# Hybrid decoder step on one core: norms by root and reciprocal per chunk, a longer conv ring, pooling on four tiles

## The chip, the cores and the metric

The kernel runs on one core of one Trainium2 chip. The metric is the device time of one execution in microseconds (us); lower is better. The engines are PE (TensorE matmul), ACT (ScalarE), DVE (VectorE), POOL (GpSimd) and SP (SyncE, which issues most of the DMAs here). Each runs its own instruction list in order, and the lists meet only at semaphores.

## The reference, cut to what matters

Two layers of an autoregressive trunk run over 576 tokens: 512 of a prompt and 8 sequences of 8 new tokens. Each layer is

```
h = rmsnorm(x, norm_g)
proj = h @ w_in                      # (576, 1024) @ (1024, 7200), fp32
lru: u = causal_conv(lru_x); out_lru = (rg_lru(u) * silu(lru_z)) @ w_lru_out
nsa: q = rope(rmsnorm(nsa_q)) ; k = rope(rmsnorm(k))     # 8 heads of 64
     o_nsa = gates . (compressed + selected + window attention)   # paged cache for the 8 sequences
     out_nsa = (o_nsa * silu(nsa_z)) @ w_nsa_out
dn:  qkv = silu(causal_conv(dn_qkv)); dq, dk = l2norm(dq), l2norm(dk)   # 4 heads of 128
     o_dn, S = gated_delta(dq, dk, dv, g, beta, S0)
     out_dn = (rmsnorm(o_dn) * silu(dn_z)) @ w_dn_out
x = x + (mg0*out_lru + mg1*out_nsa + mg2*out_dn) @ w_out
```

with `rmsnorm(x) = x * rsqrt(mean(x*x) + eps) * g` and `l2norm(x) = x * rsqrt(sum(x*x) + eps)`. The compressed keys and values of the cache are means over blocks of 32 tokens.

## The kernel before, in words

**Layout and the dense stream.** Activations lie transposed, channels on the 128 partitions and the 576 tokens along the row. The projections are a list of units (`UNITS`): one unit is 128 output columns of one weight for one half (288) of the tokens, 8 accumulating matmul steps for a projection and 4 for an output projection (`ow`). Each fp32 matmul step shows as two PE instructions in the trace. Units alternate between PSUM banks 0 and 1, so unit u waits until u-2 is evicted (`evicted`), by ACT or by DVE as `UNITS` says. All units come from one generator; `fill(n)` takes n of its steps, and PE's list puts such fills between the steps of the three mixers (`dense` and L827 are the unit matmuls). `take_to` and `take_before` put the evictions into ACT's and DVE's lists: `take_before(name, k)` evicts every unit that PE had finished emitting when it reached the k-th step of that name. Evictions therefore have fixed places in those lists, and an engine that is late with other work evicts late.

**Weights.** SP loads 256 columns of w_in at a time into a ring of two slots (`weights`, L550), and out-projection weights likewise. Slots 19 and 20 are loaded before SP waits for `dn_ok`; after that wait SP issues the cached keys and values of the first two sequences (`cached_keys(0)`, `cached_values(0)`, 16 DMAs each), and only then the weights of slot 21.

**Norms of this kernel.** Every rsqrt is exp(-0.5 ln(.)): ACT squares, PE sums over partitions with a matrix of ones (`ms_ok` steps, two halves into a pair of PSUM banks), ACT takes Ln of each chunk out of PSUM (semaphore `ln_ok`), then one ACT Exp over all chunks gives 1/root (`rstd_ok`), and DVE multiplies. It occurs at four places. (a) Row norm of x, per tile of 128 tokens (`rows_scaled`, L1395 to L1411). (b) dn: 8 chunks of 576 (L1498, L936, L1505, L1507, L1888); PE then needs all eight (`n_ok`, L958). (c) o: 4 chunks (L1561, L1130, L1565, L1568, L2004), then Silu of two gate blocks on ACT (L1571, L1572), then a product on DVE that gives `dn_ok` (L1675 on zs). (d) qk: ACT's 7 squares (L1577) wait for `dn_ok`; then PE L1143, ACT Ln L1581, Exp L1584, DVE L2013 (`nq_y`), then the rotary part: PE multiplies by a swap matrix (L1156), DVE does three operations per chunk. PE's qk loop puts three dense steps behind each chunk, the rotary loop four ahead of each; these are the first units of the merge gates (mg, a Tanh on ACT, L1456) and of the first output projection (ow, evicted by DVE, L1774).

**Conv ring.** The 12 conv channels-of-128 of dn (`dc` units) are evicted by ACT (L1438 to L1441) into a ring of EXTN = 3 column chunks (`dext`); chunk c waits until DVE has convolved chunk c - 3 (`conv_ok`). DVE's list (`mix`, L1738) does three chunks, then the scan of the recurrent mixer, then the other nine.

**Pooling.** For each pair of cached sequences (k2 = 0 to 3 in each layer) PE pools 8 pages of 128 tokens into blocks of 32 (L1276): per page and sequence one matmul with a 32-column stationary and 256 moving columns (keys and values side by side), the two sequences at PSUM partitions 0 and 32. ACT copies the result to `ckv`.

**Start.** SP loads x, then 12 small parameter rows, then the first weights. PE's first step needs the parameter rows.

Of the kernel before, what the change touches and what calls it, by code (L numbers as in the profile page):

```python
# [135 lines left out]
EXTN = 3  # L136
# [143 lines left out]
s_cn s_im s_wc s_m s_mw s_wm s_sm s_p s_pw s_tr s_tb s_ta s_mix s_or s_ot s_z dr_in dh_t  # L280
conv_ok silu_ok dc_ok sp_abs sp_exp gb_ok n_ok s0_in p_z p_y p_g p_e p_x p_s p_d p_k p_b i_w
i_wm i_x i_xm f_mm f_u f_v f_w m_mm u_mm f_m q_w q_s q_n q_oe b_gl b_pe b_so b_vt
b_vn b_vm b_sn dn_ok mg_ok v_chain a_chain small_in sm_in ln_ok xr_in xs_out wo_in st_ok kvo_ok
# [9 lines left out]
    s_tb=4, s_ta=4, s_mix=4, s_or=4, s_ot=4, s_z=8, dr_in=16, dh_t=1, conv_ok=12, silu_ok=5, dc_ok=1, sp_abs=2,  # L293
    sp_exp=3, gb_ok=1, n_ok=8, s0_in=128, p_z=5, p_y=5, p_g=20, p_e=5, p_x=5, p_s=5, p_d=5, p_k=15, p_b=5, i_w=31,
    i_wm=31, i_x=31, i_xm=31, f_mm=5, f_u=4, f_v=4, f_w=5, m_mm=3, u_mm=4, f_m=3, q_w=3, q_s=4, q_n=3, q_oe=4, b_gl=4,
    b_pe=7, b_so=1, b_vt=1, b_vn=1, b_vm=4, b_sn=4, dn_ok=1, mg_ok=32, small_in=96, sm_in=32, ln_ok=19, wo_in=32,
    st_ok=1, kvo_ok=1,)

def hybrid_trunk(nc, dram, out):  # L300

    ctx = ExitStack()
    with ctx:
# [176 lines left out]
        def _(sp):  # L480
# [7 lines left out]
            def parameters(l):  # L488
                def rows(name, k, src):
                    at, n = PAR[name]  # L490
                    sp.dma_start(prow[at + k:at + k + src.shape[0], 0:src.shape[1]], src).then_inc(s["par_in"], 16)

                def vec(name, n):
                    return at_layer(name, l).rearrange("a (j p) -> (a j) p", p=n)

                def mat(name):
                    return at_layer(name, l).rearrange("a w (c p) -> (a w c) p", p=P)

                rows("gain", 0, vec("norm_gain", P))
                rows("lconv", 0, mat("lru_conv_w"))  # L500
                rows("lcb", 0, vec("lru_conv_b", P))
                rows("ba", 0, vec("lru_ba", P))
                rows("bx", 0, vec("lru_bx", P))
                rows("lam", 0, vec("lru_lambda", P))
                rows("dconv", 0, mat("dn_conv_w"))
                rows("on", 0, vec("dn_o_norm", P))
                for half in range(2):
                    at = PAR["qn"][0]
                    sp.dma_start(prow[at:at + 1, half * HD:(half + 1) * HD], vec("nsa_q_norm", HD))\
                        .then_inc(s["par_in"], 16)  # L510
                    at = PAR["kn"][0]
                    sp.dma_start(prow[at:at + 3, half * HD:(half + 1) * HD],
                                 at_layer("nsa_k_norm", l).rearrange("a b d -> (a b) d")).then_inc(s["par_in"], 16)
# [249 lines left out]
        def _(pe):  # L763
# [109 lines left out]
            for l in range(DEPTH):  # L873
# [379 lines left out]
                for k2 in range(DEC_BATCH // 2):  # L1253
# [966 lines left out]
```

## Time and profile before

| | |
|---|---|
| median of 3 runs | 2054.73 us (2052.9 to 2055.84) |
| the profiled execution | 2055.89 us, span 2054.1 us |
| PE busy | 1954.8 us (95% of the span) |
| DVE / ACT / POOL busy | 754.0 / 567.1 / 80.6 us |
| granted TensorE clock, mean | 0.98 |
| chain that ended last | PE 90%, DVE 4%, ACT 4%, issue 1% |

Times in the trace are us from the span's start; 2055.89 - 2054.1 = 1.8 us lie around the span. A timeline row gives start, length, engine and source line, operation, output tile <- input tiles, shape, count, and in brackets the idle time before it with what ended it. PE's idle time is what the change can take away or add to, since PE is busy or waiting along nearly the whole chain.

### The profile page before, as it was taken

What the parts mean: (1) busy time and instruction counts of PE and PEld (TensorE: products, weight loads), DVE (VectorE), ACT (ScalarE), POOL (GpSimd) and SP (SyncE); (2) the same over time, 40 slices, a digit from 0 to 9 for tenths busy, and PEclk for the clock granted to TensorE, in tenths of its full rate; (3) what the DMA queues carried; (4) which work ended last, traced back from release to release, by engine and by line L of the source; (5) the groups of instructions that cost most, each with busy time, mean ns of one, the idle gap of its engine ahead of it and who ended that gap; (6) DMA issues with size and microseconds to landing.
All of it is one profiled execution on the core that took longest, in us unless ns stands there. A gap on an engine that the chain in (4) does not pass through costs nothing.

```text
span 2054.1 us, 28883 instructions
## 1 busy us (share of the span) xinstructions
PE 1954.8 (95%) x11470; PEld 1407.2 (69%) x11470; DVE 754.0 (37%) x1866; ACT 567.1 (28%) x1203; POOL 80.6 (4%) x116
## 2 busy tenths in 40 slices
PE   6999899997999999999999898999979999999999
PEld 5777688885765576777467676888857555777763
DVE  2447342413444434311124563433134453433110
ACT  4131422113346511100321333120152564111000
POOL 0000101001010000000000002010101000000000
PEclk9999999998999999999999999999999999999999
DMA  6212310112411136335032131010233101553401
GB/s 225 90 42 61 87 43 21 42 47 85 133 53 32 32 102 199 111 102 172 1 147 82 41 93 56 22 42 22 67 107 113 32 31 44 163 175 92 155 35 46
DMA packets 182494, 166.78 MB, mean 81 GB/s; under 512 B 48273, under 2 KB 173635, under 8 KB 181847
## 3 DMA queue, kind: packets, MB, share of 16 engines
q1 hardware_dynamic: 178806, 147.93, 24.0%
q0 software_dynamic: 3552, 17.00, 2.2%
q8 instruction: 91, 1.49, 0.3%
q14 instruction: 45, 0.36, 0.1%
HBM read 151.44 MB, written 21.71 MB: 84 GB/s over the span
## 4 chain that ended last, share of the span: by engine, by line
PE 90%; DVE 4%; ACT 4%; issue 1%; DMA 0%; SPq 0%; ACTq 0%; DVEq 0%
PE PS L827 60%; PE PS L767 6%; PE PS L1197 2%; PE PS L1210 2%; PE PS L1006 1%; PE PS L1276 1%; PE PS L1024 1%; PE PS L1026 1%; PE PS L1266 1%; PE PS L1095 1%; PE PS L1143 1%; PE PS L1156 1%; PE PS L936 1%; PE PS L909 1%; PE PS L1117 1%
## 5 line engine op out<-in xcount | busy, mean ns | idle before, releaser
L827 PE MATMUL PS<-hT,ring 128*128 128x288 f32 x3968 | 1077.9, 416 | 29.2 <-ACT arena L1438 8.8
L827 PEld LDWEIGHTS PS<-hT,ring 128*128 128x128 f32 x3968 | 736.5, 193 | 244.0 <-issue 24.4
L827 PE MATMUL PS<-zs,owr 128*128 128x288 f32 x768 | 211.7, 409 | 0.0
L827 PEld LDWEIGHTS PS<-zs,owr 128*128 128x128 f32 x768 | 141.5, 190 | 40.5 <-issue 4.6
L767 PE MATMUL PS<-con,arena 128*128 128x128 f32 (+5 forms) x934 | 143.6, 278 | 16.4 <-DMA arena<-in_nsa_k_norm 13.9
L767 PEld LDWEIGHTS PS<-con,arena 128*128 128x128 f32 (+5 forms) x934 | 107.6, 139 | 74.1 <-issue 44.0
L827 PE MATMUL PS<-arena 128*128 128x512 f32 (+1 forms) x320 | 124.8, 593 | 2.1 <-issue 2.1
L1456 ACT ACTIVATE sg<-PS 128x288 f32<-128x288 f32 x96 | 38.7, 404 | 292.6 <-PE PS L827 292.6
L1778 DVE SCALAR_TENSOR_TENSOR mpr<-sg,PS 128x288 f32<-128x288 f32 x64 | 29.1, 454 | 208.7 <-PE PS L827 206.0
L1738 DVE SCALAR_TENSOR_TENSOR arena<-arena,par 128x512 f32<-128x512 f32 x192 | 99.5, 518 | 6.8
L827 PEld LDWEIGHTS PS<-arena 128*128 128x128 f32 (+1 forms) x320 | 52.7, 179 | 71.1 <-issue 70.9
L2075 DVE CUSTOM_DVE_ANT_0 PS<-PS,con 128x128 f32<-128x128 f32 (+3 forms) x128 | 61.9, 506 | 67.3 <-PE PS L1197 67.3
L1608 ACT ACTIVATE arena<-PS,sm 128x128 f32<-128x128 f32 (+3 forms) x128 | 66.8, 524 | 64.7 <-DVE sm L2075 58.6
L1675 DVE TENSOR_TENSOR arena<-PS,con 128x512 f32<-128x512 f32 (+3 forms) x80 | 50.4, 657 | 63.9 <-PE PS L1006 49.7
L1599 ACT ACTIVATE arena<-arena,sm 128x128 f32<-128x128 f32 (+3 forms) x128 | 64.6, 553 | 31.6 <-DVE sm L1675 31.6
L1681 DVE TENSOR_TENSOR arena<-arena,PS 128x512 f32<-128x512 f32 (+3 forms) x70 | 43.5, 622 | 76.4 <-PE PS L1026 49.5
L1451 ACT ACTIVATE zs<-PS 128x288 f32<-128x288 f32 x32 | 13.1, 410 | 164.3 <-PE PS L827 164.3
L1197 PE MATMUL PS<-arena 64*128 64x128 f32 (+3 forms) x256 | 51.8, 482 | 4.2 <-ACT arena L1608 3.9
L1786 DVE SCALAR_TENSOR_TENSOR arena<-PS,arena 128x512 f32<-128x512 f32 x18 | 12.5, 692 | 112.0 <-PE PS L827 105.3
L1210 PE MATMUL PS<-arena 128*64 128x256 f32 x320 | 52.2, 404 | 1.4 <-DVE zs L1675 1.0
L1026 PE MATMUL PS<-arena 64*64 64x64 f32 (+1 forms) x816 | 51.2, 218 | 0.0
L1024 PE MATMUL PS<-arena 64*64 64x64 f32 (+1 forms) x800 | 51.2, 221 | 0.0
(291 smaller groups left out, 1845.6 us busy)
## 6 DMA issues: line engine op xcount, KB each, us to landing
ring<-in_w_in SPq DMA_DIRECT2D x54, 1024.0 KB, 5.3
arena<-in_cache_nsa_kv SPq DMA_DIRECT2D x128, 192.0 KB, 2.6
ring<-in_w_in SPq DMA_DIRECT2D x32, 256.0 KB, 3.6
arena<-in_state_nsa_win SPq DMA_DIRECT2D x32, 256.0 KB, 3.3
arena<-in_cache_nsa_kv SPq DMA_DIRECT2D x128, 64.0 KB, 1.9
arena<-in_w_out SPq DMA_DIRECT2D x4, 2048.0 KB, 10.4
out_win_sample<-in_state_nsa_win POOLq DMA_DIRECT2D x2, 4032.0 KB, 23.0
arena<-in_x_prompt SPq DMA_DIRECT2D x8, 512.0 KB, 9.6
```

Of the source, the lines that this page charges most:

```text
L767: return nc.tensor.transpose(dst, src, ident[0:src.shape[0], 0:src.shape[0]])
L827: ins = mm(to, w, x, start=start, stop=stop, skip_group_check=True)
L1024: mm(new[0][m], Y[m, h, m], blocks(w[m], sz, 0), start=True, stop=True)
L1026: ins = mm(new[1][m], w[m, m], blocks(Y[m, h], sz, 1), start=True, stop=True)
L1197: mm(PS[:, 4 + g, 0:q0 + P], qk7[m, r, q0:q0 + P], qk7[m, 5 + br, 0:q0 + P], start=True, stop=True).then_inc(s["a_s"], 1)
L1210: ins = mm(PS[g * HD:(g + 1) * HD, 7, rp * 2 * P:(rp + 1) * 2 * P], ktok[:, kb, col:col + HD], pTring[j % 2][:, g * 2 * P:(g + 1) * 2 * P] ...
L1599: A(p, p, ACT.Copy, scale=sm8[:, 7, u % 8:u % 8 + 1]).then_inc(s["a_n"], 1)
L1608: A(pring[slot % PRING][:, 0:width], PS[:, 4 + slot % 2, 0:width], ACT.Exp, scale=-1.0, bias=sm8[:, 0, k:k + 1], accum_out=sm8[:, 1, k:k + ...
L1675: return V.tensor_tensor(dst, a, b, ALU.mult)
L1681: return V.tensor_tensor(dst, a, b, ALU.subtract)
L1738: ins = stt(out=d, in0=e, scalar=w(j), in1=d, op0=ALU.mult, op1=ALU.add)
L2075: V.tensor_tensor_reduce(out=raw, in0=raw, in1=C("causal")[:, 3 * P - q0:4 * P], scale=-1.0, scalar=-NEG, op0=ALU.add, op1=ALU.min, accum_ ...
```

## The change

Ln and Exp give way to ACT Sqrt and a DVE reciprocal, chunk by chunk: (a) Sqrt of each tile's sum on ACT (`rt_ok`), reciprocal of 128x1 on DVE (`row_root`); (b), (c), (d) ACT takes Sqrt of each chunk out of PSUM (`root_ok`), DVE inverts that chunk of 128x576 and multiplies at once. The qk squares stand directly behind the last dn state update (`b_sn`) instead of behind `dn_ok`, the qk roots behind the o roots; the two Silus, and with them DVE's product that gives `dn_ok`, come after the qk roots. EXTN becomes 7. The pooling is done as four 32-column tiles of 128 moving columns (keys of both sequences at partitions 0 and 32, values at 64 and 96). The first layer's parameter rows are issued on ACT's queue. Two row semaphores become one.

```diff
-EXTN = 3
+EXTN = 7
 # PE: root_ok for ln_ok everywhere, same counts
 # PE, pooling
 for k in range(PAGES):
-    for b2 in range(2):
-        ins = mm(PS[32 * b2:32 * b2 + NPB, 5, 0:2 * P], con[:, at:at + NPB], page(b2, k)[:, 0:2 * P], ...
+    for i in range(4):
+        ins = mm(PS[NPB * i:NPB * (i + 1), 5, 0:P], con[:, at:at + NPB],
+                 page(i % 2, k)[:, i // 2 * P:(i // 2 + 1) * P], ...
 # ACT, rows_scaled
 for k in tiles:
     ...
-    ins = link(A(dump[:, 0:xr[k].shape[1]], xr[k], ACT.Square, accum_out=ssq[:, k:k + 1]))
+    link(A(dump[:, 0:xr[k].shape[1]], xr[k], ACT.Square, accum_out=ssq[:, k:k + 1]))
...
-    ins = A(rsd[:, k:k + 1], total, ACT.Ln, bias=C("eps"), scale=1.0 / D_MODEL)
-for k in tiles:
-    ins = A(rsd[:, k:k + 1], rsd[:, k:k + 1], ACT.Exp, scale=-0.5)
+    A(ssq[:, k:k + 1], total, ACT.Sqrt, bias=C("eps"), scale=1.0 / D_MODEL).then_inc(s["rt_ok"], 1)
 for k in tiles:
+    act.wait_ge(s["rstd_ok"], past["rstd_ok"] + k + 1)
...
+parameter_rows(act, 0)
 act.wait_ge(s["con_id"], 16)
 rows_scaled(0, (0, 1, 2))
 # ACT, dn
-    A(halves(dsq[:, n]), pair(4 + 2 * (n % 2)), ACT.Ln, bias=C("eps")).then_inc(s["ln_ok"], 1)
-act.wait_ge(s["ln_ok"], past["ln_ok"] + LN["dn"] + 8)
-A(dsq[:], dsq[:], ACT.Exp, scale=-0.5).then_inc(s["rstd_ok"], 1)
+    A(halves(dsq[:, n]), pair(4 + 2 * (n % 2)), ACT.Sqrt, bias=C("eps")).then_inc(s["root_ok"], 1)
 # ACT, o and qk
 for n in range(DN_H):
     A(dc[:, 4 + n], dc[:, n], ACT.Square).then_inc(s["sq_ok"], 1)
+act.wait_ge(s["pv"], taken(u0 + U_KV, "V"))
+take_before("b_pe", 3 + DN_H)
+act.wait_ge(s["b_sn"], past["b_sn"] + DN_H)
+for n in range(7):
+    A(rs7[:, n], qk7[:, n], ACT.Square).then_inc(s["sq_ok"], 1)
 for n in range(DN_H):
     take_before("ms_ok", MS["o"] + n + 1)
...                                            # Sqrt for Ln; the Exp of dc goes
+for n in range(7):
+    take_before("ms_ok", MS["qk"] + n + 1)
+    act.wait_ge(s["ms_ok"], past["ms_ok"] + MS["qk"] + n + 1)
+    A(halves(rs7[:, n]), pair(4 + 2 * (n % 2)), ACT.Sqrt, bias=C("eps"), scale=1.0 / HD)...
 take_to(u0 + U_MG0)
 act.wait_ge(s["pa"], taken(u0 + U_MG0, "A"))
 A(zs[:, 8:12], zs[:, 8:12], ACT.Silu).then_inc(s["silu_ok"], 1)
 A(zs[:, 4:8], zs[:, 4:8], ACT.Silu).then_inc(s["silu_ok"], 1)
-act.wait_ge(s["dn_ok"], past["dn_ok"] + 1)
...                                            # the old qk squares, Ln and Exp go
 # DVE, dn
-take_before("p_g", 1)
-dve.wait_ge(s["rstd_ok"], past["rstd_ok"] + RS["dn"])
 for n in range(8):
+    take_before("ms_ok", MS["dn"] + n + 1)
+    dve.wait_ge(s["root_ok"], past["root_ok"] + RT["dn"] + n + 1)
+    link(V.reciprocal(dsq[:, n], dsq[:, n]))
     stt(out=dc[:, n], in0=dc[:, n], ..., in1=dsq[:, n], op0=ALU.mult, op1=ALU.mult).then_inc(s["n_ok"], 1)
 # DVE, o and qk
 for n in range(DN_H):
+    take_before("ms_ok", MS["o"] + n + 1)
+    dve.wait_ge(s["root_ok"], past["root_ok"] + RT["o"] + n + 1)
+    link(V.reciprocal(dc[:, 4 + n], dc[:, 4 + n]))
     link(stt(out=dc[:, n], in0=dc[:, n], scalar=prm("on"), in1=dc[:, 4 + n], op0=ALU.mult, op1=ALU.mult))
-dve.wait_ge(s["silu_ok"], past["silu_ok"] + 4)
-mul(zs[:, 8:12], zs[:, 8:12], dc[:, 0:4]).then_inc(s["dn_ok"], 1)
-take_before("ms_ok", MS["qk"] + 7)
-dve.wait_ge(s["rstd_ok"], past["rstd_ok"] + RS["qk"])
 for n in range(7):
+    take_before("ms_ok", MS["qk"] + n + 1)
+    dve.wait_ge(s["root_ok"], past["root_ok"] + RT["qk"] + n + 1)
+    link(V.reciprocal(rs7[:, n], rs7[:, n]))
     stt(out=qk7[:, n], in0=qk7[:, n], scalar=gain, in1=rs7[:, n], ...).then_inc(s["nq_y"], 1)
+take_to(u0 + U_MG0)
+dve.wait_ge(s["silu_ok"], past["silu_ok"] + 4)
+mul(zs[:, 8:12], zs[:, 8:12], dc[:, 0:4]).then_inc(s["dn_ok"], 1)
 for n in range(7):                             # the rotary loop, as before
     take_before("nq_sw", n + 1)
```

`link` makes DVE wait for that instruction's own completion before the next. `row_root(l, k)` waits for `rt_ok` and does `V.reciprocal(rsd[:, k:k + 1], ssq[:, k:k + 1])`.

## Rows read from the trace of the kernel before

**Rows 1.** What PE waited for: engine, line, releaser: us in total, times, longest
```profile
PE PS L1143 <- ACT arena L1577: 22.3, 2, 11.1
PE PS L958 <- DVE arena L1888: 15.6, 2, 7.8
PE PS L767 <- DMA arena<-in_nsa_k_norm: 13.9, 1, 13.9
PE PS L827 <- ACT arena L1438: 8.8, 2, 4.4
```

**Rows 2.** DVE groups by line and shape: busy us, mean ns of one
```profile
L2099 DVE RECIPROCAL sm<-sm 128x8 f32<-128x8 f32 x8 | 1.6, 203 | 0.3
...
L2130 DVE RECIPROCAL sm<-sm 128x1 f32<-128x1 f32 x8 | 1.2, 153 | 0.0
...
L1721 DVE RECIPROCAL spb<-spb 128x20 f32<-128x20 f32 x2 | 0.6, 278 | 0.1
...
L1721 DVE RECIPROCAL spb<-spb 128x4 f32<-128x4 f32 x2 | 0.4, 178 | 0.1
```

**Rows 3.** Timeline of the dn norm, layer 0
```profile
223.84 0.18 DVE L1883 SCALAR_TENSOR_TENSOR g<-spb,dnp 128x20 f32<-128x20 f32 x1
...
242.03 0.74 ACT L1505 ACTIVATE arena<-PS,con 128x576 f32<-128x576 f32 x1 [2.17 <-PE PS L936]
...
245.91 0.46 DVE L1768 COPY arena<-PS 128x288 f32<-128x288 f32 x1 [4.39 <-PE PS L827]
248.16 5.44 DVE L1888 SCALAR_TENSOR_TENSOR arena<-arena 128x576 f32<-128x576 f32 x8 [1.79 <-ACT arena L1507]
...
253.66 0.59 PE L958 MATMUL PS<-g,con 128*128 128x4 f32 x2 [7.78 <-DVE arena L1888]
```

**Rows 4.** Timeline of the o and qk norms, layer 0
```profile
490.54 1.22 DVE L1678 TENSOR_TENSOR arena<-arena,PS 128x1024 f32<-128x1024 f32 x1 [2.83 <-PE PS L1117]
...
504.55 3.38 DVE L2004 SCALAR_TENSOR_TENSOR arena<-arena,par 128x576 f32<-128x576 f32 x4 [12.79 <-ACT arena L1568]
...
508.05 2.56 DVE L1675 TENSOR_TENSOR zs<-zs,arena 128x2304 f32<-128x2304 f32 x1
510.71 4.12 ACT L1577 ACTIVATE arena<-arena 128x576 f32<-128x576 f32 x7 [0.74 <-DVE zs L1675]
...
535.00 0.84 PE L827 MATMUL PS<-hT,ring 128*128 128x288 f32 x2 [3.09 <-ACT sg L1456]
...
543.15 1.13 PE L1156 MATMUL PS<-arena,con 128*128 128x288 f32 x4
```

**Rows 5.** Timeline of ACT at the start
```profile
10.84 1.28 ACT L1403 ACT_TABLE_LOAD   x1
...
14.54 2.19 ACT L1411 ACTIVATE arena<-arena,rsd 128x1024 f32<-128x1024 f32 x2
```

**Rows 6.** Windows: us, busy (count) of PE, PEld, DVE, ACT, POOL, PEclk, DMA, GB/s
```profile
536.00:537.00 1.00, 1.00 (x3) 0.71 (x3) 1.00 (x3) 0.00 (x0) 0.00 (x0) 0.50 0.13 38
```

**Rows 7.** Timeline of SP's queue: one weight slot, one batch of 16 cache DMAs
```profile
587.67 0.37 SPq L550 DMA_DIRECT2D ring<-in_w_in  x1
...
812.95 18.39 SPq L590 DMA_DIRECT2D arena<-in_cache_nsa_kv  x16
```

**Rows 8.** Timeline, layer 0: ACT's wait for DVE in the conv ring
```profile
164.50 0.41 ACT L1438 ACTIVATE arena<-PS 128x288 f32<-128x288 f32 x1 [11.17 <-DVE arena L1738]
```

**Rows 9.** Pieces of the chain in order of time: start, us, what
```profile
164.97 41.70 PE PS L827 x160
...
874.90 97.97 PE PS L827 x404
...
1180.23 40.76 PE PS L827 x160
```

**Rows 10.** Timeline: matmuls with a 32-column stationary, four tiles, then two
```profile
38.96 1.18 PE L827 MATMUL PS<-hT,arena 128*32 128x288 f32 x16
...
759.54 3.65 PE L1276 MATMUL PS<-arena,con 128*32 128x256 f32 x32
```

More of the change, by code:

```diff
@@ L292 @@
     s_sc=4, s_pv=4, s_cm=4, s_ce=4, s_cn=4, s_im=4, s_wc=4, s_m=4, s_mw=4, s_wm=4, s_sm=4, s_p=4, s_pw=4, s_tr=8,
[L293 to L297, printed above, removed]
+    s_tb=4, s_ta=4, s_mix=4, s_or=4, s_ot=4, s_z=8, dh_t=1, conv_ok=12, silu_ok=5, dc_ok=1, sp_abs=2, sp_exp=3,
+    gb_ok=1, n_ok=8, s0_in=128, p_z=5, p_y=5, p_g=20, p_e=5, p_x=5, p_s=5, p_d=5, p_k=15, p_b=5, i_w=31, i_wm=31,
+    i_x=31, i_xm=31, f_mm=5, f_u=4, f_v=4, f_w=5, m_mm=3, u_mm=4, f_m=3, q_w=3, q_s=4, q_n=3, q_oe=4, b_gl=4, b_pe=7,
+    b_so=1, b_vt=1, b_vn=1, b_vm=4, b_sn=4, dn_ok=1, mg_ok=32, small_in=96, sm_in=32, root_ok=19, wo_in=32, st_ok=1,
+    kvo_ok=1,)
 def hybrid_trunk(nc, dram, out):
@@ L474, in hh, with parameter_rows, rows, vec @@
             return ap[:, h * HALF:(h + 1) * HALF]
+        def parameter_rows(queue, l):
+            def rows(name, k, src):
+                at, n = PAR[name]
+                queue.dma_start(prow[at + k:at + k + src.shape[0], 0:src.shape[1]], src).then_inc(s["par_in"], 16)
+            def vec(name, n):
+                return at_layer(name, l).rearrange("a (j p) -> (a j) p", p=n)
+            def mat(name):
+                return at_layer(name, l).rearrange("a w (c p) -> (a w c) p", p=P)
+            rows("gain", 0, vec("norm_gain", P))
+            rows("lconv", 0, mat("lru_conv_w"))
+            rows("lcb", 0, vec("lru_conv_b", P))
+            rows("ba", 0, vec("lru_ba", P))
+            rows("bx", 0, vec("lru_bx", P))
+            rows("lam", 0, vec("lru_lambda", P))
+            rows("dconv", 0, mat("dn_conv_w"))
+            rows("on", 0, vec("dn_o_norm", P))
+            for half in range(2):
+                at = PAR["qn"][0]
+                queue.dma_start(prow[at:at + 1, half * HD:(half + 1) * HD], vec("nsa_q_norm", HD))\
+                    .then_inc(s["par_in"], 16)
+                at = PAR["kn"][0]
+                queue.dma_start(prow[at:at + 3, half * HD:(half + 1) * HD],
+                             at_layer("nsa_k_norm", l).rearrange("a b d -> (a b) d")).then_inc(s["par_in"], 16)
         block = ctx.enter_context(nc.Block())
@@ L486, in _, with small_weights @@
                 sp.dma_start(xr[4][f * T_S:(f + 1) * T_S], x_s[:, f * 512:(f + 1) * 512]).then_inc(s["x_in4"], 16)
[L488 to L513, printed above, removed]
+            def small_weights(l):
                 w_in = at_layer("w_in", l).rearrange("a (j p) c -> p (a j) c", p=P)
@@ L1572, in _ @@
                 A(zs[:, 4:8], zs[:, 4:8], ACT.Silu).then_inc(s["silu_ok"], 1)
-                act.wait_ge(s["pv"], taken(u0 + U_KV, "V"))
-                act.wait_ge(s["dn_ok"], past["dn_ok"] + 1)
-                for n in range(7):
-                    A(rs7[:, n], qk7[:, n], ACT.Square).then_inc(s["sq_ok"], 1)
-                for n in range(7):
-                    take_before("ms_ok", MS["qk"] + n + 1)
-                    act.wait_ge(s["ms_ok"], past["ms_ok"] + MS["qk"] + n + 1)
-                    A(halves(rs7[:, n]), pair(4 + 2 * (n % 2)), ACT.Ln, bias=C("eps"), scale=1.0 / HD)\
-                        .then_inc(s["ln_ok"], 1)
-                act.wait_ge(s["ln_ok"], past["ln_ok"] + LN["qk"] + 7)
-                A(rs7[:], rs7[:], ACT.Exp, scale=-0.5).then_inc(s["rstd_ok"], 1)
                 take_before("nq_sw", 7)
@@ L1707, in turned_rows @@
                             gains.rearrange("p (f c) -> p c f", f=2).unsqueeze(3).to_broadcast([P, 4, 2, n])).then_inc(s["h_ok"], 1)
+            for k in range(3):
+                row_root(0, k)
             parameters(0)
```

71 lines of the change are left out of this document (36 added, 35 removed).

## The prediction

> **What bounds the kernel now.** I read the profile's first part and the chain that ended last: PE is busy for 95% of the span and is 90% of the chain, so only PE's idle time and PE's own work can change the time. The next view is what PE waited for [rows 1]. The reader is to see four waits that this change aims at: before the qk sums (L1143, 11.1 us in each layer), before the delta-rule matmuls (L958, 7.8 us each), at the start (13.9 us once), and on the conv ring (4.4 us each). The timelines around these then show who was late, and in what order each engine's list has its work. All waits of [rows 1] together are 61 us; if all went, the time would be near 1994 us.
>
> **The price that decides: a reciprocal of 128x576.** The trace has no DVE reciprocal wider than 20, but it has four widths [rows 2]: 153 ns for 1 element per partition, 178 for 4, 203 for 8, 278 for 20. From 8 to 20 that is 75 ns for 12 elements, 6.25 ns each; from 4 to 8 again 6.25; from 1 to 4 it is 8.3. It is no cost of DVE in general: eight multiplications of width 576 take 5.44 us, 0.68 each, 1.2 ns an element [rows 3]. The last point lies on the line of the two before it. I take 153 + 575 x 6.25 = 3.75 us. Bounds: some 0.7 us, if a long reciprocal streamed as the multiplication does, and 153 + 575 x 8.3 = 4.9 us with the steepest slope. I take 3.75 because the widest lever, 8 to 20, gives it and a second pair confirms it.
>
> A chunk on DVE is then the reciprocal, its completion (some 0.04 us) and the multiplication: 3.75 + 0.04 + 0.68 = 4.47 us in dn; in o the multiplication is chained too, 3.38 / 4 = 0.85 [rows 4], so 4.64 us; in qk some 4.5 us.
>
> **dn norm.** Removed: ACT's Exp over all chunks and DVE's late multiplications; the last Ln ends at 242.77, DVE's last product at 253.60, PE goes on at 253.66 after 7.78 us of idleness [rows 3]. Added: eight reciprocals on DVE, one behind each root. A Sqrt out of PSUM is taken at the Ln's 0.74 us [rows 3], and its table load falls where the Ln's did. DVE is free at 224.02, when its softplus work ends [rows 3], and the first root is there by then. From there DVE alone sets the end: 8 x 4.47 = 35.8 us, and four evictions of q units stand between the chunks, 0.46 each [rows 3], 1.8 us: 224.0 + 37.6 = 261.6 us. PE's chunks come every 3 us, faster than 4.5, so DVE falls behind; PE then waits for those evictions (a unit needs u-2 gone), but that is hidden, since it waits for `n_ok` anyway. 261.6 against 253.6: +8.0 us in each layer. The stall doesn't go; the reciprocals take the place of the Exp.
>
> **o and qk norms.** Removed from PE's path: the Exp of o, the two Silus and the product (504.55 to 510.6) ahead of the qk squares, and the Exp of qk. The new order: `b_sn` at 491.76; seven squares 4.12 us [rows 4]; two late evictions, 0.8; a table load 1.28 [rows 5]; first root 0.74: 498.7. PE's sums for o and qk then run on from about 497 to 517 with ACT keeping pace, where they ran from 511 before: that far it is a gain. But DVE needs 4 x 4.64 + 7 x 4.5 = 50.1 us from 498.7. Queued behind it: the eviction of the first ow unit, which `take_before` puts ahead of qk chunk 4 (at 498.7 + 18.6 + 18 = 535.3; PE needs it at its 21st dense step, at about 517, and stands still for some 18 us); then, after qk chunk 6 at 549.2, the product for `dn_ok`, 2.56 us [rows 4]; the second ow eviction, at 552.3, which PE's 33rd dense step needs; and the first rotary product, 0.75. The swap matmul of chunk 2 stands behind these and starts at about 553.3. Before, it started at 543.15 [rows 4]. That is +10.1 us, and PE resumes slowly: after its 3.09 us of waiting at 535.00 [rows 4] the granted clock is 0.50, the 1.2 GHz level, with three matmuls in a microsecond [rows 6]; at that rate the swap and its dense steps take up to 1.3 more. I take +11 us in each layer; bounds at this reciprocal +9 and +12.
>
> The Silus cost PE nothing in their new place; they end at about 523 on ACT, long before DVE asks. `dn_ok` moves from 510.6 to about 551.8, and SP's whole queue behind it moves: two batches of 16 DMAs, at most 18.4 us each [rows 7], then the weights of slot 21 at about 589. The ring frees slot 20, so needs slot 21, at 587.67 in the kernel before [rows 7], 11 us later now, at 598.7. Nine microseconds cover issue and landing; if they don't, it costs the difference, some 0 to 5 us a layer. I take nothing.
>
> **Conv ring.** With EXTN = 7 chunk 6 no longer waits for `conv_ok`. Removed: ACT's wait of 11.17 us on DVE [rows 8], which cost PE 4.4 us in each layer [rows 1]. PE also restarted slowly after it: 160 matmuls took 41.70 and 40.76 us where the long dense piece gives 160 x 97.97 / 404 = 38.8 [rows 9]; that is 2.9 and 2.0 us of lower clock. The later chunks hold nobody: the 160 matmuls are one unbroken piece [rows 9], so DVE convolves a chunk in less than PE's 32 x 0.2425 = 7.8 us and catches up. Sum: -(4.4 + 2.9) - (4.4 + 2.0) = -13.7 us. Bounds: -8.8 if the clock is as slow for another reason, -13.7.
>
> **Pooling.** Before: 32 matmuls of 256 columns, two tiles at a time, 3.65 us [rows 10]. At the full rate 288 columns take 97.97 / 404 = 0.2425 us [rows 9], so 32 x 256 columns on two tiles are 3.45 us. After: 64 matmuls of 128 columns. The unit with four 32-column tiles shows that four run at once: 16 matmuls of 288 columns in 1.18 us, 0.074 each against 0.2425 alone [rows 9, 10]. On four tiles 64 x 0.108 / 4 = 1.72 us, and 0.2 for the start as before: 1.92. Gain 1.7 us, eight times: -13.6. Bounds: none, if two tiles stay the rate, and -15. ACT's copy gets shorter, off the path. SP issues two batches of cache DMAs in each pass of some 40 us, 36.8 us at most [rows 7]; with passes of 38.3 us that still fits, with little to spare.
>
> **Start.** Two of the three steps between sum and scaled row go: from 10.84 to 14.54 it was two table loads (1.28 each), Ln and Exp [rows 5]; now one load lies between the first tiles and each reciprocal is 0.15 us. The parameter rows no longer hold PE (13.9 us [rows 1]) since ACT issues them before its first square; twelve issues fill the time that ACT waits for x anyway. I take -2.4 us once; bounds 0 (x arrives no earlier) and -3.7. In the second layer row norms lie beside the output projection and change nothing.
>
> **Sum**, against the profiled 2055.9: 2 x (8.0 + 11) - 13.7 - 13.6 - 2.4 = +8.3 us, so about 2064 for that execution. It lies 1.2 us above the median, so I forecast 2063 us.
>
> **The rivals.** *A long reciprocal streams like a multiplication* (0.75 us). Then DVE's last dn chunk is done by 244.3, before PE's last fill ends at about 245.9, and 7.8 us go; in o and qk PE is held only by the Silus and the Tanh behind the qk roots, until about 525 instead of 535, and 10 go. 2 x (-7.8 - 10) - 29.7 = -65: 1989 us. For it: nothing in the trace is wider than 20. Against it: three widths on one line, eight times the slope it needs. It decides early: with 38 chunks, 19 in each layer at 8 + 11, each 0.1 us less on a reciprocal is 3.8 us, so the sum is nothing at 3.53 us and the time falls below that. 8%. *The steeper slope holds* (8.3 ns, 4.9 us): 38 x 1.17 = 45 us more, 2108 us. 7%. *Four tiles don't pay* at 128 columns, since loads of stationaries or issue bind: -13.6 falls out, 2077 us. The four-tile unit had 288 columns per load. 11%. *The conv ring only moves its wait* to DVE's chunks or to the roots behind it: -13.7 falls out, 2077 us. 4%.
>
> **How the numbers follow.** The forecast has 70%. Its own range, from the bounds of chunk time (38 x 0.15 us either way), ring, start and SP, is 2050 to 2076. With the two rivals at 2077 the range is 2048 to 2082; it leaves out the streaming and the steep reciprocal and a few per cent of tails. About 0.2%, 4 us, is what a measurement of this kernel can tell from no change. Slower by more: most of the forecast (53 of 70), the rivals at 2077 and the steep slope: 75%. Within: 13%. Faster: streaming and the forecast's lower tail, 12%.
>
> **What would show it.** Reciprocals of 128x576 in the DVE groups, at 3.75 us. PE's wait at L958's place longer than 7.8 us, released by DVE; a new PE wait of some 18 us in the merge-gate units, released by DVE's ow eviction, and one before the third swap; no wait of 11 us before the qk sums. No PE wait on ACT's conv evictions. Pooling at 1.9 us. The forecast is wrong if the reciprocal isn't near 3.75 us, or if PE isn't waiting for DVE in these two stages.

## The result and the profile after

| | before | after |
|---|---|---|
| median of 6 runs each, us | 2054.93 (2052.55 to 2056.32) | 2065.6 (2062.99 to 2069.07) |
| ratio, 95% interval | | 1.0063 [1.0052, 1.0074] |
| the profiled execution, its span | 2055.89, 2054.1 | 2069.07, 2067.3 |
| PE busy, us | 1954.8 | 1946.0 |
| span less PE busy (PE idle), us | 99.3 | 121.3 |
| DVE / ACT busy, us | 754.0 / 567.1 | 896.6 / 525.0 |
| granted TensorE clock, mean | 0.98 | 0.974 |

The change makes the kernel slower by 0.6%, about 11 to 13 us, where 2063 us was forecast (2048 to 2082, slower 75%). PE is busy for less time, since pooling got cheaper, and stands idle for 22 us more. The page's chain that ended last names the new owner (before it was PE 90%, DVE 4%, ACT 4%):

```profile
PE 85%; DVE 10%; ACT 3%; issue 1%; DMA 0%; SPq 0%; DVEq 0%; ACTq 0%
```

The price that decided, from DVE's groups (busy us, mean ns of one; in the last field the idle time ahead), beside [rows 2]:

```profile
L1891 DVE RECIPROCAL arena<-arena 128x576 f32<-128x576 f32 x16 | 59.9, 3743 | 0.0
L2013 DVE RECIPROCAL arena<-arena 128x576 f32<-128x576 f32 x14 | 52.5, 3747 | 0.1
...
L2008 DVE RECIPROCAL arena<-arena 128x576 f32<-128x576 f32 x8 | 30.0, 3753 | 13.9 <-ACT arena L1567 13.7
```

All 38 take 3.75 us, to the digit what the line through widths 4, 8 and 20 gave. What PE waited for (us in total, times, longest), to be held against [rows 1]:

```profile
PE PS L830 <- DVE arena L1776: 49.5, 4, 18.2
PE PS L960 <- DVE arena L1892: 17.5, 2, 9.6
PE PS L770 <- DMA arena<-in_nsa_k_norm: 10.1, 1, 10.1
PE PS L830 <- DVE arena L1770: 8.9, 4, 3.2
```

The conv-ring wait (8.8 us) and the wait ahead of the qk sums (22.3 us) are gone, and 49.5 us of waits for DVE's ow eviction (L1776) stand in their place. The wait at the delta-rule matmuls has grown a little: 7.9 us in layer 0, 9.6 in layer 1. In front of it PE now also waits four times, 8.9 us in all, for DVE's late evictions of q units (L1770), which the list of the kernel before does not have. PE's timeline of layer 0 shows both:

```profile
236.51 5.84 PE L830 MATMUL PS<-hT,ring 128*128 128x288 f32 x16 [3.19 <-DVE arena L1770]
250.23 0.59 PE L960 MATMUL PS<-g,con 128*128 128x4 f32 x2 [7.89 <-DVE arena L1892]
```

The 16 matmuls behind the eviction took 5.84 us, at a granted clock of 0.50 from 238 to 240 us; in the kernel before the same 16 took 4.04.

The table goes by marks that both timelines have: how much later than before (negative: earlier) a mark comes, and what that adds to the mark ahead of it. The forecast's terms stand beside it.

| stage | mark | layer 0: offset, step | layer 1: offset, step | forecast a layer |
|---|---|---|---|---|
| start | long dense piece of 240 matmuls | -2.1, -2.1 | | -2.4, once |
| conv ring | DVE's softplus done | -10.9, -8.8 | +0.7, -5.1 | -7.3, -6.4 |
| dn norm | PE back at full clock | -2.7, +8.3 | +8.4, +7.7 | +8.0 |
| to the last state update (`b_sn`) | its end | +0.6, +3.3 | +8.4, 0.0 | 0 |
| o and qk norms | first pooling | +12.6, +12.0 | +20.0, +11.5 | +11 |
| pooling | long dense piece of 404 | +5.8, -6.8 | +13.2, -6.8 | -6.8 |

Layer 1 begins at +5.8. The steps sum to +13.2 us, the difference of the two spans; the forecast's sum was +8.3. Every stage lies within 1.5 us of its term but one, the stretch ahead of `b_sn` in layer 0, which no term covered.

### The profile page after: what moved, and what is told of

Read it like the earlier page. It is cut to its first block, busy times and chain, and to the rows that moved or that the text cites. A ratio compares the mean times of both kernels' runs of the same rounds, so it can differ in the third digit from the quotient of the medians.

```text
span 2067.3 us, 29410 instructions
## 1 busy us (share of the span) xinstructions
PE 1946.0 (94%) x11726; PEld 1409.6 (68%) x11726; DVE 896.6 (43%) x1916; ACT 525.0 (25%) x1171; POOL 80.4 (4%) x116
## 4 chain that ended last, share of the span: by engine, by line
PE 85%; DVE 10%; ACT 3%; issue 1%; DMA 0%; SPq 0%; DVEq 0%; ACTq 0%
PE PS L830 57%; PE PS L770 5%; DVE arena L1891 3%; DVE arena L2013 2%; PE PS L1199 2%; PE PS L1212 2%; PE PS L1008 1%; PE PS L1026 1%; PE PS L1028 1%; PE PS L1268 1%; PE PS L1097 1%; PE PS L911 1%; PE PS L1119 1%; PE PS L1278 1%; PE PS L1353 1%
## 5 line engine op out<-in xcount | busy, mean ns | idle before, releaser
L830 PE MATMUL PS<-zs,owr 128*128 128x288 f32 x768 | 217.9, 418 | 49.5 <-DVE arena L1776 49.5
L1674 DVE TENSOR_TENSOR arena<-arena,PS 128x512 f32<-128x512 f32 (+3 forms) x70 | 43.5, 622 | 78.7 <-PE PS L1028 49.5
L1891 DVE RECIPROCAL arena<-arena 128x576 f32<-128x576 f32 x16 | 59.9, 3743 | 0.0
L2013 DVE RECIPROCAL arena<-arena 128x576 f32<-128x576 f32 x14 | 52.5, 3747 | 0.1
L1028 PE MATMUL PS<-arena 64*64 64x64 f32 (+1 forms) x816 | 51.2, 218 | 0.0
```

The lines of the kernel that those rows point to most:

```text
L830: ins = mm(to, w, x, start=start, stop=stop, skip_group_check=True)
L1028: ins = mm(new[1][m], w[m, m], blocks(Y[m, h], sz, 1), start=True, stop=True)
L1891: link(V.reciprocal(dsq[:, n], dsq[:, n]))
L2013: link(V.reciprocal(rs7[:, n], rs7[:, n]))
```

## Experiments: each gain alone

**The ring alone.** In the kernel before:

```diff
-EXTN = 3
+EXTN = 7
```

> The kernel before with EXTN = 7 and nothing else. Theory: PE's 4.4 us waits in each layer and the 2.9 and 2.0 us of lowered clock behind them go, 2054.5 - 13.7 = 2041 us (2038 to 2044), and the 160 matmuls behind become part of one unbroken piece. Rival, the clock was low for another reason and only the waits go: 2054.5 - 8.8 = 2046 us. Rival, the wait moves to DVE's later chunks: 2054 us.

Measured 2038.8 us (before on the same chip 2053.4; 0.9929 [0.9912, 0.9945]): -14.6, against -13.7 forecast. In the chain of the kernel before, a piece of 48 matmuls and the piece of 160 [rows 9] lay apart, with ACT and DVE between them; here they are one piece:

```profile
129.59 67.77 PE PS L827 x272
...
1136.84 67.61 PE PS L827 x272
```

In the kernel before the granted clock was 0.50 from 165 to 170 us, right behind the wait; here it is 1.00 from 160 to 195. So the lowered clock did belong to the wait, and nothing took its place.

**The pooling alone.** In the kernel before, the four-tile loop of the diff with its copies.

> The kernel before with only the four-tile pooling. Theory: 1.7 us less in each of eight passes, 2054.5 - 13.6 = 2041 us (2038 to 2044); 64 matmuls in 1.9 us, the period between two poolings from 40.1 to 38.4 us. Rival, the passes are held by the cache loads of 16 DMAs that SP issues twice in each, and the shorter pooling ends in a wait for them: the period stays near 40 us and the time near 2054 us.

Measured 2039.1 us (0.9931 [0.9915, 0.9948]): -14.3, against -13.6. The first two poolings (start, length, operation):

```profile
716.55 1.96 PE L1276 MATMUL PS<-arena,con 128*32 128x128 f32 x64 [0.84 <-issue]
...
754.91 1.96 PE L1276 MATMUL PS<-arena,con 128*32 128x128 f32 x64
```

Against 3.65 us of [rows 10], 1.96 each. The period is 38.4 us (754.91 - 716.55), as expected, so the cache loads don't hold it.

**The start.** In the changed kernel:

```diff
-            parameter_rows(act, 0)
...
+            parameter_rows(sp, 0)
             small_weights(0)
```

> The changed kernel with the first layer's parameter rows issued by SP again, behind x; the row roots stay. Read at the start alone: PE's first turns of x at 13.40 us in the changed kernel and 15.74 before, the first dense step at 19.87 and 21.97. Theory: the rows' queue is what held PE (13.9 us waiting for the last row), so with the rows on SP the first turn falls back to 15.5 or later and the dense stream to about 21.9. Rival, the two steps less on ACT bring the gain and the queue none: 13.4 and 19.9.

PE's first wait, for the last parameter row, the first turn of x behind it and the first step of the dense stream (bracket: idle time before):

```profile
12.57 0.39 PE L771 MATMUL PS<-con,arena 93*128 93x93 f32 x1 [12.57 <-DMA arena<-in_nsa_k_norm]
13.92 5.45 PE L771 MATMUL PS<-con,arena 128*128 128x128 f32 x24 [0.96 <-ACT arena L1410]
20.17 1.18 PE L831 MATMUL PS<-hT,arena 128*32 128x288 f32 x16 [0.80 <-DVE hT L1668]
```

With the rows back on SP they land 2.5 us later (12.57 for 10.07), yet the first turn of x starts only 0.5 us later (13.92 for 13.40) and the dense stream 0.3 us later (20.17 for 19.87); in the kernel before it was 15.74 and 21.97. The expectation was wrong. Not even the 0.5 us can be put down to the queue, since ACT's first work waited that much longer for x itself, first in the changed kernel, then here:

```profile
5.52 1.28 ACT L1398 ACT_TABLE_LOAD   x1 [5.52 <-DMA arena<-in_x_prompt]
```

```profile
6.04 1.28 ACT L1399 ACT_TABLE_LOAD   x1 [6.04 <-DMA arena<-in_x_prompt]
```

The other nine profiles with the rows on ACT's queue start the dense stream anywhere from 19.27 to 20.59 us, and the three with the old start from 21.35 to 21.97. So most of the 2.1 us at the start comes from the shorter path through ACT (one root, no Ln and Exp), and a gain of the queue is not shown. The longest wait in the list was not the one to remove. This is one execution.

## Experiments: the norms

**All three norms back,** the rest of the change kept. In the changed kernel, cut to dn (o and qk alike, with their old order):

```diff
-ACT.Sqrt ... root_ok
+ACT.Ln ... root_ok
+A(dsq[:], dsq[:], ACT.Exp, scale=-0.5)
...
-link(V.reciprocal(dsq[:, n], dsq[:, n]))
```

> The changed kernel with the dn, o and qk norms as they were (Ln per chunk, one Exp, qk squares behind the dn product); ring of seven, four-tile pooling, parameter rows on ACT's queue and the row roots stay. Theory of the forecast's terms: the stage table of the two profiles puts -2.1 on the start, -13.9 on the ring and -13.6 on the pooling, so 2054.9 - 29.6 = 2025 us (2022 to 2029). Rival, the ring's and the pooling's gains exist only because PE waits longer for DVE later and would otherwise come back as the old waits: 2040 us or more.

Measured 2026.0 us (0.9859 [0.9842, 0.9876]). The gains are real and they stay; the norms alone turn -28.5 us into +11.

**dn only** (o and qk back):

> The changed kernel with only the o and qk norms as they were; dn keeps root and reciprocal per chunk. Theory: dn alone costs +8 us a layer over the run with all three norms back, so 2025 + 16 = 2041 us (2038 to 2045), and the wait at the delta-rule matmuls stays at 9.6 us. Rival, the two norms share one cost (the clock lowered by the first stall is paid in the second): dn alone under 10 us, near 2033, or over 22, near 2048.

Measured 2041.4 us (0.9946 [0.9929, 0.9964]): 15.4 us over the run above, 7.7 a layer.

**o and qk only** (dn back):

> The changed kernel with only the dn norm back to Ln and one Exp; o and qk keep root and reciprocal per chunk. Theory: the two norms add up, the changed kernel less the 15.4 us that dn cost between the runs with all norms back and with dn only: 2065.6 - 15.4 = 2050 us (2046 to 2054), that is 24 us over the run with the norms back. The forecast's own term was 22, without the slow clock behind the second wait for an ow eviction. Rival, the dn stall's low clock is part of that 24: 2046 us or less.

Measured 2046.5 us (0.9966 [0.9954, 0.9979]): 20.5 over the norms back, between the theory's 2050 and the rival's 2046 or less. So dn costs 15.4 us alone and 19.1 on top of o and qk (2065.6 - 2046.5), and o and qk 20.5 alone and 24.2 on top of dn. The two together are 39.6, where 38 was forecast. The 3.7 us that belong to neither alone are less than the times of any one of these four kernels lie apart (5 to 7 us), so they are not shown to be there. PE's idle time, span less PE busy, shows no such excess: it is 87.8 us with the norms back, 99.1 with dn only, 112.1 with o and qk only, and 121.3 with both, so idleness adds 11.3 and 24.3 alone and 33.5 together. What differs in these profiles is busy time: PE did the same matmuls in 1938.4 and 1935.4 us in these two and in 1946.0 in the changed kernel, but in 1940.6 in its second profile, which the last run of this section looks at.

**Is it the length of the reciprocals?** In the changed kernel, at all three places:

```diff
-link(V.reciprocal(x, x))
+link(V.tensor_scalar(x, x, 0.1, None, ALU.min))
```

> The changed kernel with each 128x576 reciprocal replaced by one tensor-scalar minimum of the same width (the inversion is left out); order, waits and roots are untouched. Theory, the length of the reciprocals is the cause: the streaming rival's sum holds, 2054.9 - 65 = 1990 us (1985 to 2000), with PE's waits for the ow eviction gone and 38 x 3 us of DVE time gone. Rival, the new order is the cause (Silus and product behind the qk roots, Tanh and Silu table loads between them, a clock lowered by the stalls): the time stays above 2030 us.

Measured 1984.2 us (0.9663 [0.9647, 0.9679]), 81 us under the changed kernel with the same order, the same semaphore waits and the same roots. Of PE's waits for DVE in these stages nothing is left; the longest in its waits are the start and the Tanh behind the Silus:

```profile
PE PS L770 <- DMA arena<-in_nsa_k_norm: 10.6, 1, 10.6
PE PS L830 <- ACT sg L1455: 9.1, 10, 3.7
```

DVE's busy time fell by 122 us (896.6 to 774.3) for these 81: with chunks this short PE no longer waits for DVE in these stages, and the rest of what DVE saves buys nothing. This is also about what the forecast's streaming rival would have been worth: its 1989 us was near.

**Does the time follow it one for one?** In the changed kernel, at all three places:

```diff
-link(V.reciprocal(x, x))
+V.reciprocal(x[:, 0:384], x[:, 0:384])
+link(V.tensor_scalar(x[:, 384:T], x[:, 384:T], 0.1, None, ALU.min))
```

> The changed kernel with each long reciprocal cut to the first 384 of 576 columns; the other 192 get one tensor-scalar minimum instead (their inversion is left out). Theory, the time follows the length of DVE's chain one for one over 38 chunks: a reciprocal of 384 takes 153 + 383 x 6.25 = 2.55 us, 1.2 less, the minimum adds 0.25 to 0.45, so 38 x 0.75 to 0.95 = 28 to 36 us less than 2065.6: 2033 us (2029 to 2038). Rival, DVE's chain is not what PE waits for in all of it (PE's sums or ACT's roots take over once it is shorter): a gain under 20 us, above 2045 us.

Measured 2025.8 us (0.9856 [0.9828, 0.9884]), 40 under the changed kernel, more than the 28 to 36 expected. The groups say why:

```profile
L1891 DVE RECIPROCAL arena<-arena 128x384 f32<-128x384 f32 x16 | 40.7, 2544 | 0.0
...
L1892 DVE TENSOR_SCALAR arena<-arena 128x192 f32<-128x192 f32 x16 | 3.1, 196 | 0.0
```

and DVE's timeline of one dn chunk (start, length), first of the changed kernel, where a multiplication and an eviction of 0.45 us lie between the two rows, then of this run:

```profile
222.27 3.75 DVE L1891 RECIPROCAL arena<-arena 128x576 f32<-128x576 f32 x1
...
227.10 3.74 DVE L1891 RECIPROCAL arena<-arena 128x576 f32<-128x576 f32 x1
```

```profile
220.77 2.54 DVE L1891 RECIPROCAL arena<-arena 128x384 f32<-128x384 f32 x1
223.23 0.20 DVE L1892 TENSOR_SCALAR arena<-arena 128x192 f32<-128x192 f32 x1
223.46 0.76 DVE L1893 SCALAR_TENSOR_TENSOR arena<-arena 128x576 f32<-128x576 f32 x1
224.13 0.45 DVE L1770 COPY arena<-PS 128x288 f32<-128x288 f32 x1
224.50 2.54 DVE L1891 RECIPROCAL arena<-arena 128x384 f32<-128x384 f32 x1
```

A chunk with its eviction takes 224.50 - 220.77 = 3.73 us instead of 227.10 - 222.27 = 4.83, so 1.10 less, and 38 of them 42 us. The reciprocal shrank by the 1.20 us expected; it was the added minimum that I put too high (0.25 to 0.45, where it adds 0.1, since it overlaps its neighbours). So over this cut of 1.1 us a chunk the time follows DVE's chain one for one, and PE still waits for it in both stages:

```profile
PE PS L830 <- DVE arena L1776: 23.4, 4, 9.5
PE PS L960 <- DVE arena L1893: 12.6, 2, 6.3
```

The slope holds at full width: the qk chunks took 3747 ns at 576 columns and 2547 at 384, (3747 - 2547) / 192 = 6.25 ns an element.

**Is the wait that PE's list names the cost?** DVE evicts the first ow unit ahead of the seven qk chunks instead of behind the fourth:

```diff
 for n in range(7):
-    take_before("ms_ok", MS["qk"] + n + 1)
+    take_before("ms_ok", MS["qk"] + max(n + 1, 5))
     dve.wait_ge(s["root_ok"], ...)
```

> The changed kernel with DVE's eviction of the first ow unit moved ahead of the seven qk reciprocals (it stood behind the fourth). PE's longest waits of the changed kernel, 18.2 us in each layer, are released by that eviction. Theory: the eviction is only where PE happens to stand; what sets the end is DVE's chain, which must finish all seven qk chunks, the product and the second ow eviction before the third swap. So PE does its steps earlier and waits longer behind them: the 18 us wait goes, another of about the same length comes before the swaps, the third swap starts within 2 us of where it did, 2065 us (2060 to 2069). Rival, the wait named is the cost: up to 2 x 18 us less, 2030 us.

Measured 2066.0 us (1.0069 [1.0052, 1.0085]): no change from the changed kernel. The list of waits:

```profile
PE PS L830 <- DVE arena L1776: 44.1, 2, 22.7
...
PE PS L830 <- ACT sg L1455: 8.3, 10, 3.3
```

PE's timeline in layer 0 (bracket: idle time before):

```profile
549.72 1.33 PE L830 MATMUL PS<-zs,owr 128*128 128x288 f32 x2 [21.34 <-DVE arena L1776]
550.84 2.13 PE L1158 MATMUL PS<-arena,con 128*128 128x288 f32 x4
```

and the same of the changed kernel:

```profile
536.35 4.21 PE L830 MATMUL PS<-zs,owr 128*128 128x288 f32 x8 [18.17 <-DVE arena L1776]
...
552.73 1.33 PE L830 MATMUL PS<-zs,owr 128*128 128x288 f32 x2 [6.28 <-DVE arena L1776]
553.85 2.13 PE L1158 MATMUL PS<-arena,con 128*128 128x288 f32 x4
```

DVE's first o reciprocal, here and in the changed kernel:

```profile
496.20 3.75 DVE L2008 RECIPROCAL arena<-arena 128x576 f32<-128x576 f32 x1 [6.83 <-ACT arena L1567]
```

```profile
499.21 3.75 DVE L2008 RECIPROCAL arena<-arena 128x576 f32<-128x576 f32 x1 [6.83 <-ACT arena L1567]
```

The two waits of 18.2 and 6.3 us have become one of 21.3, and a wait of 3.3 for the Tanh ahead of it (8.3 us in the list, 1.7 in the changed kernel). The third swap (the matmuls of L1158 above) starts 54.64 us behind the first o reciprocal in both (550.84 - 496.20 and 553.85 - 499.21). A wait of 18 us could be taken away for nothing, because the end of the stage is set by DVE's whole chain and not by the place of that eviction in it.

**The clock.** The changed kernel once more:

> The changed kernel itself once more. Its six times fell in two groups, three at 2063.0 to 2063.5 with a mean granted clock of 0.977 and three at 2067.7 to 2069.1 with 0.974 to 0.975; the profiled one was of the upper group, and in it the 64 matmuls of L1097 in layer 0 took 10.68 us where the others took 8.4 to 8.9. Theory: the groups differ in the stretch of half clock around L1097 (3.3 us over the kernel before in layer 0, none in layer 1) and not in any wait: a profile of the lower group has L1097 near 8.7 us in both layers and all waits as they were; the times again lie in 2062 to 2070. Rival, the groups differ in a wait (a DMA's landing, the start): another wait list.

Measured 2065.2 us (1.0060 [1.0040, 1.0079]); times from 2060.55 to 2067.37 this time, so no two groups. The profiled execution took 2063.87 us, 5.2 less than the first profile, with the same waits but for half a us at the start: 49.6 for the ow evictions, 17.5 at L960, 10.6 at the start. PE's busy time is 1940.6 us instead of 1946.0, and its idle time 121.5 instead of 121.3, so the difference is PE's own pace; the mean granted clock is 0.977 instead of 0.974. Windows around L1097 in layer 0 (us; busy of PE, PEld, DVE, ACT, POOL with counts; granted clock; DMA share, GB/s), first of the first profile:

```profile
456.00:460.00 4.00, 4.00 (x32) 4.00 (x32) 0.00 (x0) 0.00 (x0) 0.00 (x0) 0.83 0.00 0
460.00:464.00 4.00, 4.00 (x21) 4.00 (x20) 0.00 (x0) 0.00 (x0) 0.00 (x0) 0.50 0.00 0
464.00:468.00 4.00, 4.00 (x16) 3.57 (x16) 0.42 (x1) 0.00 (x0) 1.44 (x1) 0.50 0.00 0
468.00:472.00 4.00, 4.00 (x12) 2.77 (x11) 0.68 (x1) 0.41 (x1) 4.00 (x3) 0.50 0.58 163
472.00:476.00 4.00, 4.00 (x20) 3.09 (x19) 1.10 (x4) 0.22 (x1) 2.07 (x2) 0.96 0.28 99
```

then of this one:

```profile
456.00:460.00 4.00, 4.00 (x24) 4.00 (x24) 0.00 (x0) 0.00 (x0) 0.00 (x0) 0.60 0.00 0
460.00:464.00 4.00, 4.00 (x12) 3.28 (x13) 0.42 (x1) 0.41 (x1) 2.56 (x2) 0.50 0.00 0
464.00:468.00 4.00, 4.00 (x14) 2.81 (x13) 0.68 (x1) 0.00 (x0) 4.00 (x3) 0.62 0.85 259
468.00:472.00 4.00, 4.00 (x20) 2.81 (x19) 2.28 (x4) 1.40 (x3) 0.95 (x1) 1.00 0.01 3
```

The 64 matmuls of L1097 move 16 columns each, each behind a weight load of its own (the row is that of the first profile: shortest, median and longest in ns, first and last start, both layers):

```profile
L1097 PE MATMUL PS<-arena x128: 179/263/375, 455.6 to 1489.1; 128*128 128x16 f32 x128
```

The profile shows no idle time of PE here, and the clock still falls to 0.50, the 1.2 GHz level, while they run, and stays there beyond them: for about 14 us in the first profile and 10 us in the second. The kernel before does it too, for about 7 us, so the dip itself is nothing that the change made:

```profile
464.00:468.00 4.00, 4.00 (x16) 3.71 (x17) 0.42 (x1) 0.00 (x0) 1.09 (x1) 0.50 0.00 0
468.00:472.00 4.00, 4.00 (x14) 2.81 (x14) 0.68 (x1) 0.41 (x1) 4.00 (x3) 0.66 0.48 123
```

How long it stays down differs between executions of the same program: L1097 took 10.68 us in the first profile and 9.10 here in layer 0, 8.61 and 8.66 in layer 1. Long ones are not bound to layer 0 either: with 384-column reciprocals the timeline has 11.17 us in layer 0 and 11.00 in layer 1. But the theory put all of the difference between the two profiles here, and only 1.6 us of the 5.2 are; 1.4 lie in the piece of 272 matmuls (67.64 us, here 66.24), 1.6 behind the dn wait, where the clock comes back later (0.59 from 254 to 258 us, here 1.00 from 252 to 256), and 0.6 at the start. Why a stretch is longer in one execution than in another stays open.

## Experiments: a version without long reciprocals

**Ln, and Exp per chunk in two batches.** In the changed kernel, cut to dn; qk after chunks 5 and 7, then o:

```diff
+for lo, hi in ((0, 5), (5, 8)):          # behind Ln of chunk n
+    if n + 1 == hi:
+        for m in range(lo, hi):
+            A(dsq[:, m], dsq[:, m], ACT.Exp, scale=-0.5).then_inc(s["rstd_ok"], 1)
```

> The changed kernel with Ln and Exp again, but the Exp per chunk in two batches (dn: after chunks 4 and 7; qk: after chunks 4 and 6, then o), in the new order of the qk squares, DVE multiplying chunk by chunk, the o product inside the rotary loop. No reciprocal of 128x576 is left. Theory: dn's wait falls from 7.8 to about 1.5 us and the 14 us of waits in o and qk (11.1 and 3.1) to about 4, so 2025 - 2 x (6 + 10) = 1993 us (1985 to 2003). Rival, the four table loads more in each stage (1.28 us each) stand in the path of PE's sums and hold it: 2012 us or more.

Measured 2028.8 us (0.9880 [0.9863, 0.9896]), no better than the norms simply put back. dn did what was expected, with 1.1 us left at L960. In o and qk new waits ate the gain:

```profile
PE PS L830 <- ACT sg L1455: 18.9, 10, 8.6
...
PE PS L830 <- DMA ring<-in_w_in: 9.2, 2, 5.2
```

A Tanh of the merge gate stood on ACT behind qk's Exp, o's Exp and two Silus (8.6 us); and `dn_ok`, behind the fifth rotary chunk, came so late that SP's queue reached the weights at 570.73 and PE waited for them (5.2 us and 4.0). SP's timeline, issue by issue:

```profile
532.84 18.94 SPq L592 DMA_DIRECT2D arena<-in_cache_nsa_kv  x16
...
553.05 17.16 SPq L597 DMA_DIRECT2D arena<-in_cache_nsa_kv  x16
...
570.73 0.51 SPq L552 DMA_DIRECT2D ring<-in_w_in  x1
```

This is the price that the prediction put at nothing, 0 to 5 us a layer, when it moved `dn_ok` past the qk norm: the changed kernel doesn't pay it, but there PE stands still for 24 us meanwhile (18.2 and 6.3).

**The same with those waits taken out.** o's Exp directly behind its Ln, the waiting Tanh ahead of qk's Exp, one Silu moved into ACT's idle time ahead of the qk squares, the product behind the third rotary chunk:

```diff
+take_before("nq_sw", 1)                  # the Tanh that PE waits for
 for n in range(7):
     A(rs7[:, n], rs7[:, n], ACT.Exp, scale=-0.5).then_inc(s["rstd_ok"], 1)
...
 for n in range(7):                       # DVE, rotary
     ...
+    if n == 2:
+        mul(zs[:, 8:12], zs[:, 8:12], dc[:, 0:4]).then_inc(s["dn_ok"], 1)
```

> The changed kernel with Ln and Exp per chunk again, no long reciprocal: dn in two batches as in the run before with split Exp; o's Exp directly behind its four Ln, then the seven Ln of qk, the waiting merge-gate Tanh, then qk's Exp by chunk; the Silu of the nsa gate ahead of the qk squares, the other Silu behind the qk Exp, the product that gives dn_ok behind the third rotary chunk. Theory: what held PE in the split-Exp run was the Tanh behind Exp and Silus (8.6 us a layer), the first qk swap behind that, and the late dn_ok (5.2 and 4.0 us of waiting for a weight slot); with them gone the time comes near that of the run without reciprocals, 1984 plus about 3 us a layer: 1990 us (1985 to 2000). Rival, the table loads themselves are the price: 2010 us or more.

Measured 1991.4 us (0.9702 [0.9686, 0.9719]): 62 us under the kernel before and 74 under the changed one. What is left of PE's waits for weights and at the delta-rule matmuls:

```profile
PE PS L830 <- DMA ring<-in_w_in: 2.6, 2, 1.4
...
PE PS L960 <- DVE arena L1904: 2.2, 2, 1.1
```

It loads ACT's tables 43 times where the split-Exp version loads them 41 times and the norms put back 35 times: the number of loads was not the price. Four things moved at once here, so what each of them is worth alone isn't shown.

## Why the prediction was right, and by how much it was off

The sign, the mechanism and the size came out: 2065.6 against 2063. The sum is not right by two errors that cancel: without the norms the rest of the change is worth -28.5 us (forecast -29.7), and the norms cost 39.6 (forecast 38). By its steps:

- **Reciprocal.** 3.75 us forecast, 3743 to 3753 ns measured. Four widths of 20 and less gave a figure at 576, and at 384 too (2.55 us; 2.544 measured). The trace had a fifth width as well, 2, at 164 ns, and the line through 4, 8 and 20 gives 165.5 there. Two readings beside it were loose and changed nothing: the slope is some six times what streaming needs ((750 - 153) / 575 = 1.04 ns), not eight, and another group of width 1 took 164 ns, so the steep slope rested on one row.
- **dn.** DVE's chain from its release to the last product: 37.6 us forecast, 213.00 to 250.18 = 37.2 measured. +8.0 a layer, +8.3 and +7.7 in the stages, 15.4 us for both in a run. That PE's waits for the q evictions are hidden held too: they and the slower matmuls behind them come ahead of a wait for DVE that is there anyway.
- **o and qk.** With `b_sn` as zero, forecast and measured (layer 0): first o reciprocal 6.9 and 6.8 us, second ow eviction 60.5 and 59.9, third swap 61.5 and 61.5. +11 a layer against +12.0 and +11.5: the step that was mis-sized is the resumption. I had allowed 0.9 us for low clock behind these waits, but between the third swap and the first pooling 1.9 and 1.3 us go.
- **Conv ring.** -13.7; -14.6 alone, -13.9 in the stages. Taking the 4.9 us of slow matmuls behind the wait as the wait's own was right: a gain of 8.8 would have left 2045 us in that run, and it measured 2038.8.
- **Pooling.** -13.6; -13.6 in the stages, -14.3 alone. The four-tile row of another unit carried over to 128 columns: 1.92 us forecast, 1.95 measured.
- **Start.** -2.4; -2.1, most of it by the shorter root path. That the parameter rows' queue helps, which the forecast also counted on, no run shows; here the right size is partly luck.
- **What no term held.** The profiled execution lies 13.2 us above the one before, not 8.3. Most of the difference is the 3.3 us ahead of `b_sn` in layer 0, around L1097, and the 1.5 us more in o and qk. The second profile of the changed kernel is 5.2 us shorter with the same waits, so a part as large as this comes and goes between executions. PE's busy time is above its sum in both (1946.0 and 1940.6 us, where 1954.8 less 13.6 of pooling less 4.9 behind the ring is 1936.3), but some of that, in dn, lies ahead of a wait and costs nothing.

The rivals: streaming would have given about the 1984 of the run without inversion, near the 1989 worked out, and failed at the reciprocal; the steep slope failed there too; the four tiles paid; the ring's wait moved nowhere.

## What to carry to other kernels

Price a long operation by fitting the widths that the trace has, then lay its chunks end to end on the engine that runs them and ask whether the consumer's pace is slower than that: here 4.5 us a chunk met a consumer of 2.4 to 2.9. A wait that a list names is worth its length only if nothing behind it waits for the same engine anyway; otherwise it moves, as the 18 us did. When a reordering delays a signal, write down every queue that hangs on it, since a delay that a stall hides today is the next wait once the stall is gone.

## What the runs showed of the hardware that was not expected

The granted clock falls to 0.50 without any idle time of PE in the profile, in the stretch of 64 matmuls of 16 columns (4.00 us of 4.00 busy in each window), for about 7 us in the kernel before and for about 14 and 10 us in two executions of the changed one, whose waits are the same but for half a us at the start. A reciprocal on DVE costs 6.25 ns an element from 4 to 576 elements per partition, and 3.75 us at 576, where a multiplication of that width takes 0.7 to 0.8. A tensor-scalar minimum of 128x192 took 196 ns, and added only some 0.1 us to a chain, beside 2544 ns for a reciprocal of twice its width.
